# Odd cores: transposed keys in two PSUM banks of their own, prefix state products one slot later

### What is the reference?

```python
def step(S, inp):                      # one chunk: q, k, v, log decay
    o = o_inter + einsum('bhij,bhje->bhie', scores, vi)   # o_inter = (q * exp(G)) @ S
    kd = ki * jnp.exp(Glast - G)
    S_new = jnp.exp(Glast)[..., None] * S + einsum('bhcd,bhce->bhde', kd, vi)
    return S_new, o
```

### What was edited?

On odd cores transposed keys alternate between bank 5 and bank 7, by the parity of their number; neither bank is used otherwise there while units 1 and later are projected. `ktp` and `kt` no longer wait for the output bank, and wait for the copy of the keys two before them instead of the last ones. `o` no longer waits for the keys' copy. `kvp` goes from two slots behind its `ktp` to three, and the own chunks begin one slot later. Even cores are as before.

```diff
--- before.py
+++ after.py
@@ -201,9 +201,9 @@
         out[0].append(("go", k))
         for c in range(8):
             out[2 * c].append(("ktp", k, c))
-            out[2 * c + 2].append(("kvp", k, c))
+            out[2 * c + 3].append(("kvp", k, c))
         out[14].append(("x3", k, -1))
-        a0 = 17
+        a0 = 18
     else:
         out = [[] for _ in range(62)]
         out[0] += [("go", k), ("qk", k)]
@@ -675,6 +675,10 @@
         for on_it in N_ON:
             x3_at[N_ON[on_it]] = N_X3[("x3", on_it[1], min(on_it[2] + 1, 8))]
 
+        def keys_bank(n):
+
+            return ps[5 + 2 * (n % 2)][:, 0:256] if PRE else ps[4][:, 256:512]
+
         def kv_of_kt(n):
 
             return kv_at[n]
@@ -776,10 +780,10 @@
                     ins.then_inc(qk_done, 1)
                 elif kind == "ktp":
                     c0, c1 = it[2] * 128, it[2] * 128 + 128
-                    o_bank_free(k, 0)
-                    w.wait_ge(ktk_ready, N_KT[it])
+                    w.wait_ge(ktk_ready, N_KT[it] - 1)
+                    o = keys_bank(N_KT[it])
                     for dt in range(nd):
-                        ins = pe.matmul(ps[4][:, 256 + dt * 128: 384 + dt * 128], lhsT=KTP[:, dt, c0:c1], rhs=IDB, start=True, stop=True)
+                        ins = pe.matmul(o[:, dt * 128:dt * 128 + 128], lhsT=KTP[:, dt, c0:c1], rhs=IDB, start=True, stop=True)
                     ins.then_inc(ktr_done, 1)
                 elif kind == "kvp":
                     c = it[2]
@@ -793,10 +797,14 @@
                     ins.then_inc(kv_done, 1)
                 elif kind == "kt":
                     c0, c1 = it[2] * 128, it[2] * 128 + 128
-                    o_bank_free(k, it[2])
-                    w.wait_ge(ktk_ready, N_KT[it])
+                    if PRE:
+                        w.wait_ge(ktk_ready, N_KT[it] - 1)
+                    else:
+                        o_bank_free(k, it[2])
+                        w.wait_ge(ktk_ready, N_KT[it])
+                    o = keys_bank(N_KT[it])
                     for dt in range(nd):
-                        ins = pe.matmul(ps[4][:, 256 + dt * 128: 384 + dt * 128], lhsT=KTt[kb][dt][:, c0:c1], rhs=IDB, start=True, stop=True)
+                        ins = pe.matmul(o[:, dt * 128:dt * 128 + 128], lhsT=KTt[kb][dt][:, c0:c1], rhs=IDB, start=True, stop=True)
                     ins.then_inc(ktr_done, 1)
                 elif kind == "kv":
                     i = it[2]
@@ -831,7 +839,8 @@
                     i = it[2]
                     c0, c1 = i * 128, i * 128 + 128
                     o_bank_free(k, i)
-                    w.wait_ge(ktk_ready, N_KT[("kt", k, min(i, LK))] + 1)
+                    if not PRE:
+                        w.wait_ge(ktk_ready, N_KT[("kt", k, min(i, LK))] + 1)
                     w.wait_ge(mask_done, 8 * k + i + 1)
                     carried = i or PRE
                     if carried:
@@ -1105,7 +1114,7 @@
                 w.wait_ge(ktr_done, n + 1)
                 if n >= 2:
                     w.wait_ge(kv_done, kv_of_kt(n - 2) + 1)
-                act.activation(out=KTK[n % 2][:, 0:nd * 128], in_=ps[4][:, 256:256 + nd * 128], func=AF.Identity, scale=scale).then_inc(ktk_ready, 1)
+                act.activation(out=KTK[n % 2][:, 0:nd * 128], in_=keys_bank(n)[:, 0:nd * 128], func=AF.Identity, scale=scale).then_inc(ktk_ready, 1)
 
             def step(it):
                 kind, k = it[0], it[1]
```

### What does the profiler show before the change?

How to read it: one execution, slowest core, us unless ns; L and a number is a source line. 1 busy time by engine, 2 the same in 40 slices (tenths; PEclk the granted TensorE clock), 3 DMA queues, 4 the chain that set the end, 5 groups by cost and what they waited for, 6 DMA issues and landing times.

```text
span 2071.3 us, 29948 instructions; the slowest of 8 cores (2031.4 to 2071.3 us)
## 1 busy us (share of the span) xinstructions
PE 1977.2 (95%) x10938; PEld 1041.7 (50%) x10938; DVE 841.7 (41%) x1467; ACT 547.2 (26%) x1126; POOL 79.5 (4%) x152
## 2 busy tenths in 40 slices
PE   3999999999999999999999999999999999999996
PEld 2647565655655644444444444444444444444454
DVE  3824443544322313222123474434443454334456
ACT  3423232344543534011111222201220122012254
POOL 0000000000000000000000000000000000000000
PEclk9999999999999999999999999999999999999998
DMA  9631413132222223454556244445435544454434
GB/s 237 221 62 22 76 31 67 22 67 47 42 44 44 42 54 60 96 112 93 112 102 132 53 90 85 73 78 102 82 64 88 91 82 76 71 102 88 77 72 164
DMA packets 33863, 171.89 MB, mean 83 GB/s; under 512 B 3232, under 2 KB 10160, under 8 KB 19248
## 3 DMA queue, kind: packets, MB, share of 16 engines
q0 software_dynamic: 20912, 132.21, 36.3%
q1 hardware_dynamic: 12800, 37.67, 5.2%
HBM read 292.11 MB, written 9.96 MB: 146 GB/s over the span
## 4 chain that ended last, share of the span: by engine, by line
PE 89%; DVE 4%; issue 3%; ACT 2%; DMA 2%; DVEq 0%; ACTq 0%; SPq 0%
PE ps L716 28%; PE ps L995 24%; PE ps L939 20%; PE ps L741 8%; PE ps L924 5%; DMA arena<-xo 2%; PE ps L791 1%; PE ps L842 0%; PE ps L729 0%; DVE arena L1371 0%; DVE arena L1380 0%; PE ps L809 0%; DVE arena L1537 0%; DVE arena L1372 0%; DVE arena L1545 0%
## 5 line engine op out<-in xcount | busy, mean ns | idle before, releaser
L716 PE MATMUL ps<-arena 128*128 128x512 bf16 (+1 forms) x2880 | 656.9, 379 | 0.0
L995 PE MATMUL ps<-arena 128*128 128x512 bf16 x2352 | 510.1, 379 | 1.0 <-ACT arena L1287 0.5
L939 PE MATMUL ps<-arena 128*128 128x512 bf16 (+3 forms) x2096 | 417.4, 361 | 9.2 <-DVE arena L1682 7.2
L716 PEld LDWEIGHTS ps<-arena 128*128 128x128 bf16 (+1 forms) x2880 | 275.5, 98 | 297.2 <-issue 2.4
L995 PEld LDWEIGHTS ps<-arena 128*128 128x128 bf16 x2352 | 230.0, 98 | 278.9 <-issue 2.0
L939 PEld LDWEIGHTS ps<-arena 128*128 128x128 bf16 x2096 | 203.0, 98 | 223.2 <-issue 12.8
L741 PE MATMUL ps<-arena 128*128 128x256 bf16 x2048 | 251.3, 275 | 1.8 <-DVE arena L1344 1.8
L741 PEld LDWEIGHTS ps<-arena 128*128 128x128 bf16 x2048 | 198.3, 99 | 27.3 <-issue 2.2
L1287 ACT ACTIVATE arena<-ps 128x512 f32<-128x512 f32 x126 | 75.4, 598 | 492.3 <-PE ps L995 491.4
L1579 DVE TENSOR_TENSOR arena<-arena,ps 128x512 f32<-128x512 f32 (+3 forms) x176 | 111.8, 638 | 219.8 <-PE ps L939 219.8
L1571 DVE TENSOR_TENSOR arena<-ps,arena 128x512 f32<-128x512 f32 x64 | 44.3, 692 | 208.5 <-PE ps L924 203.4
(11 more groups left out here) (115 smaller groups left out, 1284.3 us busy)
## 6 DMA issues: line engine op xcount, KB each, us to landing
arena<-w_fgu POOLq DMA_DIRECT2D x44, 1024.0 KB, 8.2
arena<-w_rec POOLq DMA_DIRECT2D x28, 1024.0 KB, 9.2
arena<-w_fd POOLq DMA_DIRECT2D x32, 704.0 KB, 6.4
arena<-w_ma POOLq DMA_DIRECT2D x16, 1024.0 KB, 8.2
arena<-xo SPq DMA_DIRECT2D x8, 1024.0 KB, 13.0
arena<-xp SPq DMA_DIRECT2D x8, 1024.0 KB, 6.4
arena<-w_mu POOLq DMA_DIRECT2D x16, 512.0 KB, 8.2
arena<-xoT SPq DMA_DIRECT2D x16, 512.0 KB, 7.8
```

The source lines that it names most:

```text
L716: ins = pe.matmul(o, lhsT=wv[:, kt, c0:c0 + m], rhs=h[:, kt, :], start=kt == 0, stop=kt == KT - 1)
L939: ins = pe.matmul(o, lhsT=wv[:, kt, (nt % 2) * 128:(nt % 2) * 128 + 128], rhs=MT[:, kt, t0:t1], start=kt == 0, stop=kt == nk - 1)
L995: ins = pe.matmul(o, lhsT=lh[:, kt, :], rhs=rh[:, kt, c0:c1], start=fresh and kt == 0, stop=kt == 7, skip_group_check=not fresh)
```

### How fast was the old version?

| what | value |
|---|---|
| time, median of 3 runs | 2075.25 us |
| lowest run | 2074.62 us |
| profiled execution: time / span of its slowest core (core 3) | 2072.98 / 2071.3 us |
| spans of odd cores 1, 3, 5, 7 | 2068.3, 2071.3, 2069.0, 2070.0 us |
| spans of even cores 0, 2, 4, 6 | 2032.7, 2032.9, 2033.3, 2031.4 us |
| TensorE busy on core 3 | 1977.2 us (95%) |
| VectorE / ScalarE busy on core 3 | 841.7 us (41%) / 547.2 us (26%) |
| share of TensorE in the chain that ended last | 89% |

### What was predicted before the run?

TensorE was taken to bound the kernel in the recurrences: 8.6 + 7.2 + 9.8 = 25.6 us saved, less perhaps 1 us, so 2075.25 - 24.6 = 2050.7 us; predicted 2051 us, between 2044 and 2066 us.

### Faster or slower?

The kernel now needs 1.4% less time.

The kernel as changed took 2046.19 and 2045.49 us, against 2074.62 and 2075.25 us before; the ratio is 0.9862, interval 0.9838 to 0.9885, or 1.4% faster.

The account below looks back on a forecast made before the run.

Parts of the forecast that it names:

- TensorE bounds the stretch and every pause there counts in full: Recurrences between dense matmuls, core 3: TensorE's short waits, 28.0 us in all, each lie on the path that sets the end.
- all 8.6 us at the prefix state product go: `kvp`, waiting on ScalarE's copy of the keys: one more slot removes all 8.6 us in 12 waits, the longest 1.2 us.
- the own chunks' key transposes lose their 19.3 us of waits: `kt` no longer waits for the norming of the chunk before: 10.8 us in 14 waits and 8.6 us in 6.
- up to one slot, 1.2 us, of each pause is hidden: At `kt`, about 1.2 us of each pause is saved; the rest returns at `x3`, which transposes the same normed output.
- 1 us elsewhere: Perhaps 1 us taken off the saving, for waits that come closer once TensorE runs ahead.
- The sum, 24.6 us saved: Whole kernel: 8.6 + 7.2 + 9.8 = 25.6 us, less perhaps 1 us, taken from 2075.25 us.
- Its two terms for the key transposes: Savings at `kt`: about 7.2 us of the six waits summing to 8.6, about 9.8 us of the fourteen summing to 10.8.
- the clock might fall once the pauses are gone: Strongest way to end slower: clock at 0.98, not 0.993, over the span loses 27 us, about 2078 us; slower by over 2%: 0.01.

### Why was the prediction right in its direction and partly wrong in its account?

The main cause of the gain: TensorE hardly stands still any longer in the recurrences of the odd cores (its waits there fell from 28.0 to 3.3 us). Two things did it that overlap: where the chunks' steps now fall among the dense work, and the banks. From the first prefix transpose to the last transpose of a normed output (the stretch, below) an odd core at full clock took 662.1 us before and 635.8 us after, 26.3 us less. With the slots moved first, the runs share this out so:

| step, each on top of the one before | stretch | gain |
|---|---|---|
| kernel before | 662.1 us | |
| own chunks one slot later | 650.8 us | 11.3 us |
| prefix state products one slot later | 646.7 us | 4.1 us |
| keys in two banks of their own; prefix transposes no longer wait for the output's bank, nor the output for the keys' copy | 637.0 us | 9.7 us |
| own key transposes no longer wait for the norming | 635.8 us | 1.2 us |

The shares depend on the order. The slots bring 15.4 us by themselves and the banks 10.9 us on top. The banks alone, at the old slots, left 650.8 us, 11.3 us less than before; but there the clock dipped on all four odd cores, which took back 3.4 us (5.1 us on core 3), so at full clock they would be worth about 14.7 us and the slots on top about 11.6 us. By the time of the whole kernel, the slots alone gave 2055.79 us and the banks alone 2060.51 us, against 2075.03 us. Neither part is the cause by itself.

- **That TensorE bounds the stretch and every pause there counts in full: right.** The pauses fell from 28.0 to 3.3 us, 24.7 us, and the stretch by 26.3 us. What the other 1.6 us are is not shown. They are no fixed price for each pause: with the wait for the norming put back into the changed kernel, the waits rose by 2.1 us and the stretch by only 1.2 us.
- **That all 8.6 us at the prefix state product go: right, but not by its slot alone.** With both slot changes and no banks, eight waits of 3.3 us came up at the next prefix transpose, which needed the same copy; with two banks these go too. With one spare bank in place of two the stretch was 4.5 us longer.
- **That the own chunks' key transposes lose their 19.3 us of waits because they leave the output's bank, with the own chunks' extra slot put at nothing: this is the step that failed.** Leaving the bank does remove these waits, but at the new slots hardly any are left to remove. The prediction counted an added slot only for the state product, and took the norming to come as late as before. Starting the own chunks one slot later, with nothing else changed, took this wait from 19.3 to 4.7 us and the time from 2077.75 to 2062.73 us. With the wait put back into the changed kernel, the time was 2045.82 to 2048.89 us and the stretch only 1.2 us longer. In retention the wait was long because of VectorE's order: at the old slot it stood idle 0.81 us for the state product and only then did the state update, up to four rotation steps of 0.69 us and the scaling; at the new slot the rotations come first and fill that idle time (5.38 us from statistics to the end of the scaling before, 4.61 us after). In the kernel before with only the scaling placed one slot earlier in VectorE's order, retention's waits fell from 10.8 to 2.2 us and the time from 2077.75 to 2067.06 us. In gated linear attention the timeline shows VectorE's scans and ScalarE's exponentials for the decay tables ahead of the statistics, and those waits stayed at 8.5 us; that they cause the delay was not tested alone.
- **That up to one slot, 1.2 us, of each pause is hidden and the rest, about 2.4 us, comes up again at the transpose of the normed output, and 1 us elsewhere: the sum held and its parts did not.** 0.3 us came up there and 3.0 us elsewhere, as the slot change had already brought the norming forward. With the banks alone, at the old slots, that transpose waited 7.3 us: three pauses of 2.23 us were still 2.0 us.
- **The sum, 24.6 us saved, where the ratio of 0.9862 makes it 28.6 us: mis-sized by some 4 us.** Its two terms for the key transposes were not added up by their own rule. The six waits in gated linear attention are three of 0.62 and three of 2.23 us, of which at most 1.2 us each makes 5.5 us and not 7.2 us; of the fourteen in retention one exceeds a slot (1.68 us), which makes 10.3 us and not 9.8 us. That the waits fell by 24.7 us, as forecast, is thus partly luck. Left out of the sum were the 1.6 us above and 3.4 us of clock on the slowest core. On that core the stretch fell by 29.8 us and the span by 27.8 us, as the rest of it grew by 2.0 us, which is not explained.
- **That the clock might fall once the pauses are gone: it went the other way.** The two odd cores whose granted clock had dropped to 0.50 after a pause lost 3.4 us to it; after the change the clock from 500 to 700 us was 1.00 on every odd core (before, 0.98 on those two). The page "TensorE: Matmul & The Clock Gate" of the Trainium skill says the same in its part on the clock gate: the array has two rates, recent idleness brings the lower one, and how many matmuls run slow varies from run to run of one kernel. By that, fewer pauses should help the clock. The traces agree for the whole change (13 matmuls in 2 us at 0.50, 22 at 1.00) but not for each step: with the banks alone the waits fell from 28.0 to 15.9 us, and yet all four odd cores dipped, after pauses that were still 2.0 us long.

On the banks themselves: the page "PSUM — Partial Sum Buffer" of the Trainium skill states, on bank collisions, that the hardware does not hold one engine back when another is at the same bank, so that the program must do it by bank and not by address. By that, keys beside an output have to wait for its norming although they lie in other columns. No run here shows two engines meeting in one bank. What the runs price are the guards: at the new slots 10.9 us for sharing the output's bank, of which 1.2 us is the own key transposes' wait for the norming and 4.5 us what one spare bank costs against two.

### What carries over to other kernels?

When small steps are threaded into dense work on engines with fixed order, ask for a late result what stands ahead of it in the order of the engine that makes it; a buffer that frees the waiter hides the lateness only until the next step that needs the result. A slot more for one chain moves it against every other engine's work, so test the shift alone before crediting the buffer. Look for a new wait at the neighbour that needs the same data (here the next transpose), and free both together.

### What did the runs show of the hardware?

A single pause of 2.0 to 2.2 us could cost more than itself. On core 3 of the kernel before, the granted clock fell from 1.00 to 0.50 (2.4 to 1.2 GHz) within 1 us of the end of such a pause at 544.69, and was back at 1.00 by 550 us; core 7 had two such dips as well, while on cores 1 and 5 the same pauses left the clock alone. In the stretch this made 665.6 against 662.2 us, 1.7 us for each dip. Of the three pauses of 2.23 us on core 3, those ending at 544.69 and 695.11 drew a dip and the one ending at 620.76 us did not (1.00 in all windows from 617 to 627 us). The kernel before, the banks alone and the earlier scaling alone had 36 pauses of 2.0 to 2.23 us on their odd cores between them, and 17 drew a dip (4 of 12, 9 of 12 and 4 of 12). What decides is not shown. In the five runs whose longest wait in the recurrences was 1.4 us or less, the clock stayed at 1.00 there and the stretch differed by at most 0.1 us between the four odd cores; with waits of 2.0 or 2.2 us left it differed by 1.8 to 3.5 us.
